# Stream blocks that follow each other are fetched in pairs, one 1 MB transfer for two 512 KB blocks

### What is the reference?

```python
def rms_norm(x, g):
    y = x * lax.rsqrt(jnp.mean(x * x, axis=-1, keepdims=True) + EPS)
    return y * g

h = rms_norm(x, g_mix)                    # x: 512 x 2048, float32
proj = h @ w_in                           # w_in: 2048 x 12288
q_a, k_a, v_a, z_a, q_b, k_b, v_b, z_b, g_a, g_b = jnp.split(proj, split_at, axis=-1)
y_a = moba_attention(q_a, k_a, v_a, rel_bias) * silu(z_a)   # 8 heads x 128, own and past blocks of 256
y_b = retention(q_b, k_b, v_b) * silu(z_b)                  # 8 heads x 128, decaying causal mask
merged = sigmoid(g_a) * (y_a @ w_a) + sigmoid(g_b) * (y_b @ w_b)
x = x + merged @ w_out
x = x + sigmoid(rms_norm(x, g_ple) @ w_ple_gate) * (p @ w_ple_proj)
return rms_norm(x, g_final)
```

### What does the change do?

Two neighbouring blocks of the queue, both of the kinds "own", "fold" or "val" and not among the last 4, get two neighbouring slots (an even one and the next) and one transfer of 8 KB per partition; the host lays such two blocks side by side in memory, row by row. The transfer waits until both slots are empty, and the steps of both blocks wait for its one semaphore. Where no pair of slots is free, the planner holds the pair back if at least AT_HAND blocks have been given a slot and not been read, and else gives the first block a slot of its own. Single blocks take slots without a free neighbour first. The blocks, their order, and TensorE's steps stay.

```diff
+SINGLE_BEGIN, SINGLE_END = 0, 4
+AT_HAND = 10
...
+PAIR_SLOTS = [*range(0, NAT_SLOT, 2), TURN_SLOT, CTX_SLOT, GATE_SLOT, DECAY_SLOT]
+OTHER_HALF = {**{slot: slot + 1 for slot in PAIR_SLOTS}, **{slot + 1: slot for slot in PAIR_SLOTS}}
...
-    lands, highs = {}, {}
+    lands, highs, leads = {}, {}, {}
...
+    pairable = {e[1] for e in queue[SINGLE_BEGIN:len(queue) - SINGLE_END] if e[0] in ("own", "fold", "val")}
+    eaten = set()
...
+            if s in pairable and len(queue) > 1 and queue[1][1] in pairable:
+                second = queue[1][1]
+                at = {place[0]: place for place in fits if place[0] not in until or used_at[second] < until[place[0]]}
+                whole = [slot for slot in at if slot in PAIR_SLOTS and slot + 1 in at]
+                if whole:
+                    first = min(whole, key=lambda slot: max(free.index(at[slot]), free.index(at[slot + 1])))
+                    leads[s] = second
+                    for block, slot in ((s, first), (second, first + 1)):
+                        queue.pop(0)
+                        free.remove(at[slot])
+                        lands[block] = at[slot]
+                    continue
+                if len(set(lands) - eaten) >= AT_HAND:
+                    return
             if not fits:
                 return
+            slots = {place[0] for place in free}
+            place = min(fits, key=lambda p: (0 if p[0] not in OTHER_HALF else 1 if OTHER_HALF[p[0]] not in slots else 2,
+                                             free.index(p)))
             queue.pop(0)
-            free.remove(fits[0])
-            lands[s] = fits[0]
+            free.remove(place)
+            lands[s] = place
...
+            eaten.add(e[1])
...
+LANDS, HIGHS, LEADS = share_slots()
+LEAD_OF = {second: first for first, second in LEADS.items()}
+
+W_QUEUED = [e for e in QUEUE if e[0] in BLOCKS and e[0] != "xT"]
+W_NUMBER = {e[1]: w for w, e in enumerate(WEIGHTS)}
+W_AT = {e[1]: n * P * STEP for n, e in enumerate(W_QUEUED)}
+
+LANDINGS = {s: 1 + sum(LANDS[t][0] == LANDS[s][0] and t not in LEAD_OF for t in before) for before, s in
...
+    def pair_slots(base, size, firsts):
+        over_pairs = overlay(base, size)
+        for first in firsts:
+            pairs[first] = over_pairs(f"pair{first}", [P, 2 * STEP])
...
+    pair_slots(x_at, 4 * STEP * NAT_SLOT, range(0, NAT_SLOT, 2))
...
         def raw_of(s):
+            if s in LEADS:
+                return pairs[LANDS[s][0]][:, 0:STEP]
+            if s in LEAD_OF:
+                return pairs[LANDS[s][0] - 1][:, STEP:]
             return raw[LANDS[s][0]][:, :]
 
         def landing(s):
-            return raw_landed[LANDS[s][0]], 16 * LANDINGS[s]
+            lead = LEAD_OF.get(s, s)
+            return raw_landed[LANDS[lead][0]], 16 * LANDINGS[lead]
...
+            def weights_at(s, blocks):
+                return w_stream[W_AT[s]:W_AT[s] + blocks * P * STEP].rearrange("(p c) -> p c", c=blocks * STEP)
+
             for e in QUEUE:
                 kind = e[0]
                 if kind in BLOCKS:
                     s = e[1]
+                    if s in LEAD_OF:
+                        continue
                     slot_empty(LANDS[s][1])
+                    if s in LEADS:
+                        slot_empty(LANDS[LEADS[s]][1])
+                        semaphore, _ = landing(s)
+                        sp.dma_start(pairs[LANDS[s][0]][:, :], weights_at(s, 2)).then_inc(semaphore, 16)
+                        continue
                     if kind == "xT":
                         src = x_t[e[2]]
                     else:
-                        src = w_stream[W_OF[(kind,) + e[2:]]]
+                        src = weights_at(s, 1)
...
-    return blocks
+    stream, at = np.empty(len(WEIGHTS) * P * STEP, np.float32), 0
+    for e in W_QUEUED:
+        s = e[1]
+        if s in LEAD_OF:
+            continue
+        members = [W_NUMBER[t] for t in ([s, LEADS[s]] if s in LEADS else [s])]
+        unit = np.concatenate([blocks[w] for w in members], axis=1)
+        stream[at:at + unit.size] = unit.reshape(-1)
+        at += unit.size
+    return stream
...
```

More of the change, by code:

```diff
@@ L404, in share_slots @@
     give()
-    return lands, highs
-LANDS, HIGHS = share_slots()
-LANDINGS = {s: 1 + sum(LANDS[t][0] == LANDS[s][0] for t in before) for before, s in
+    return lands, highs, leads
+LANDS, HIGHS, LEADS = share_slots()
[4 more added lines that the diff above has]
+LANDINGS = {s: 1 + sum(LANDS[t][0] == LANDS[s][0] and t not in LEAD_OF for t in before) for before, s in
             ((order[:i], s) for order in [[e[1] for e in QUEUE if e[0] in BLOCKS]] for i, s in enumerate(order))}
@@ L481, in hybrid_block @@
     slots, raw = [], []
+    pairs = {}
+    def pair_slots(base, size, firsts):
+        over_pairs = overlay(base, size)
+        for first in firsts:
+            pairs[first] = over_pairs(f"pair{first}", [P, 2 * STEP])
     def landing_slots(base, size, count):
@@ L526, in hybrid_block @@
     landing_slots(k_at + 10 * KIB, 8 * KIB, 2)
+    pair_slots(k_at + 10 * KIB, 8 * KIB, [TURN_SLOT])
     landing_slots(q_at, 4 * KIB, 1)
@@ L529, in hybrid_block @@
     landing_slots(ctx_at, 8 * KIB, 2)
+    pair_slots(ctx_at, 8 * KIB, [CTX_SLOT])
     landing_slots(gates_at, 8 * KIB, 2)
+    pair_slots(gates_at, 8 * KIB, [GATE_SLOT])
     landing_slots(ple_at, 4 * KIB, 1)
@@ L533, in hybrid_block @@
     landing_slots(decay_at, 8 * KIB, 2)
+    pair_slots(decay_at, 8 * KIB, [DECAY_SLOT])
     landing_slots(table_at, 4 * KIB, 1)
```

### What did one profiled run look like?

The page is one execution under the profiler, slowest core; times in us unless marked ns, Lnnn a source line. Parts: engine busy times, 40 slices in busy tenths (PEclk is TensorE's granted clock), DMA queues, the critical chain, the costliest instruction groups (busy, mean ns, idle before and its releaser), DMA issues.

```text
span 494.0 us, 7308 instructions; the slowest of 8 cores (491.2 to 494.0 us)
## 1 busy us (share of the span) xinstructions
PE 458.0 (93%) x3058; PEld 277.7 (56%) x3058; DVE 148.8 (30%) x231; ACT 146.5 (30%) x244; POOL 29.7 (6%) x37
## 2 busy tenths in 40 slices
PE   0999999799999998999999989999999899999964
PEld 0756564464555554777666527888888433333422
DVE  2637443862422327422331282000000102011012
ACT  4415437522321333223321144223332300001012
POOL 4500200062000000000000000000000000000000
PEclk9999999999999999999999999999999999999999
DMA  7999999999999999999999999999999999999992
GB/s 209 340 339 320 330 336 325 342 319 336 324 329 335 332 334 331 327 333 327 336 328 332 330 336 320 335 333 334 318 335 335 327 337 338 338 315 341 339 318 81
DMA packets 44504, 159.01 MB, mean 322 GB/s; under 512 B 5252, under 2 KB 5510, under 8 KB 44472
## 3 DMA queue, kind: packets, MB, share of 16 engines
q1 hardware_dynamic: 44312, 158.34, 97.1%
q10 hardware_dynamic: 160, 0.21, 0.1%
HBM read 157.99 MB, written 0.54 MB: 321 GB/s over the span
## 4 chain that ended last, share of the span: by engine, by line
PE 82%; DVE 6%; DMA 5%; ACT 4%; issue 2%; SPq 0%; DVEq 0%; ACTq 0%
PE bank L839 33%; PE bank L829 12%; PE bank L830 12%; PE bank L831 11%; PE bank L976 6%; DMA raw<-in_w_stream 4%; PE bank L920 2%; PE bank L1010 2%; DMA cols_sb<-in_cols 1%; DVE slot L1344 1%; PE bank L983 1%; ACT k_swap L1243 1%; DVE slot L1338 1%; PE bank L840 1%; ACT slot L1151 1%
## 5 line engine op out<-in xcount | busy, mean ns | idle before, releaser
L840 PE MATMUL bank<-raw,h 128*64 128x512 f32 x256 | 117.3, 597 | 0.0
L839 PE MATMUL bank<-raw,h 128*64 128x512 f32 x256 | 117.3, 597 | 0.0
L829 PE MATMUL bank<-slot,slot 128*128 128x512 f32 x128 | 52.6, 411 | 15.8 <-DVE slot L1344 15.8
L839 PEld LDWEIGHTS bank<-raw,h 128*64 128x64 f32 x256 | 32.2, 137 | 59.0 <-issue 59.0
L1338 DVE SCALAR_TENSOR_TENSOR slot<-raw,cols_sb,slot 128x512 fp32r<-128x512 f32 x48 | 36.1, 793 | 61.5 <-ACT slot L1146 61.4
L830 PE MATMUL bank<-slot,slot 128*128 128x512 f32 x128 | 51.0, 398 | 0.0
L831 PE MATMUL bank<-slot,slot 128*128 128x512 f32 x128 | 50.8, 397 | 0.0
L1146 ACT ACTIVATE slot<-raw,cols_sb 128x512 fp32r<-128x512 f32 x48 | 32.0, 715 | 59.8 <-PE bank L831 53.4
L1344 DVE TENSOR_TENSOR slot<-raw,slot 128x1024 fp32r<-128x1024 f32 x24 | 30.8, 1282 | 57.9 <-ACT slot L1151 57.2
L829 PEld LDWEIGHTS bank<-slot,slot 128*128 128x128 f32 x128 | 24.6, 192 | 31.2 <-issue 24.0
L1279 ACT ACTIVATE ctx_sb<-bank,cols_sb 128x512 f32<-128x512 f32 x32 | 22.0, 688 | 55.1 <-PE bank L831 55.1
(11 more groups left out here) (171 smaller groups left out, 603.4 us busy)
## 6 DMA issues: line engine op xcount, KB each, us to landing
raw<-in_w_stream SPq DMA_DIRECT2D x291, 512.0 KB, 18.7
raw<-in_x_t SPq DMA_DIRECT2D x8, 512.0 KB, 15.2
raw<-in_w_stream SPq DMA_DIRECT2D x2, 256.0 KB, 17.8
out<-ple SPq DMA_DIRECT2D x1, 320.0 KB, 2.5
turn_sb<-in_c_turn SPq DMA_DIRECT2D x2, 128.0 KB, 16.5
table<-bias_row SPq DMA_DIRECT2D x8, 32.0 KB, 11.4
out<-ple ACTq DMA_DIRECT2D x1, 192.0 KB, 2.8
onehot<-in_c_onehot SPq DMA_DIRECT2D x1, 66.0 KB
```

Source lines behind the costliest of these rows:

```text
L829: pe.matmul(acc, st_hi, mv_hi, start=first, stop=False)
L839: pe.matmul(acc[0:OWN, :], st, left, start=first, stop=last)
L840: return pe.matmul(acc[OWN:P, :], st, right, start=first, stop=last)
```

### What were the times without the change?

| what | value |
|---|---|
| median of 3 runs | 496.54 us (495.86 to 515.2) |
| profiled execution, its own time | 496.07 us |
| its span on the slowest core (core 6) | 494.0 us |
| spans of the 8 cores | 491.2 to 494.0 us |
| granted TensorE clock, mean per core | 0.989 to 0.998 |
| TensorE matmul busy (PE) | 458.0 us, 93% |
| VectorE, ScalarE busy | 148.8 us (30%), 146.5 us (30%) |
| DMA | 159.01 MB in 44504 packets, mean 322 GB/s |

### Faster or slower?

The edit cost 0.56% of the run time.

With the change the kernel takes 499.13 us (median of 10 runs) against 496.49 us for the kernel before (median of 10 runs beside them). The ratio is 1.0056, with a 95% interval of 1.0044 to 1.0068: slower by half a per cent, 2.6 us, and clear of noise. The profiled execution took 498.08 us, with a span of 496.0 us on the slowest core, again core 6.

The account below looks back on a forecast made before the run. The prediction took the weight stream to bound the kernel from start to end, with TensorE close behind. It summed 496.5 us less 2 us of stream plus 2 us for gaps and late starts to about 496.5 us, range 487 to 506.

Parts of the forecast that it names:

- about 2 us back from longer rows: Over the 482 us of weight stream: fewer transfers and packets give back 0 to 1%, about 2 us.
- about 2 us lost to slots that must be empty together: Pairs sent only when the second slot is empty: 2 us added for gaps and late starts of TensorE.
- the weight stream: Start to end: DMA engines busy 97.1% of the span, last transfer landing at 485.2 us, 8.8 us of work after.
- looks to me like a limit on bytes rather than on packets: Full stretches at 332 to 334 GB/s: bytes set the rate, so only 0 to 1% of 482 us returns.
- its way to a faster kernel: Each packet: a fixed 10 ns, half saved, 5 of 196 ns, 12 us off: 485 us; over 2% faster 0.12.
- losing two or three leaves the DMA engines fed nearly everywhere: Blocks on their way, twelve and at the least nearly six: two or three fewer still feed the engines nearly everywhere.
- its way to a slower kernel: Around long steps the queue runs dry, some ten places losing 1.57 us each, 16 us: 512 us; over 2% slower 0.15.

### Why the prediction of no change was wrong

The forecast was no change at all, as the sum of two small terms: about 2 us back from longer rows, and about 2 us lost to slots that must be empty together. Measured was 499.13 against 496.49 us, ratio 1.0056 (1.0044 to 1.0068).

The main cause of the slowdown is that the paired stream runs dry where slots come free slowly, above all between 345 and 365 us: there SyncE waited 19.5 of 20 us for the slots of the next pair, and the share of the DMA engines' time in use fell from 1.01 to 0.71 (0.67 to 0.77 over the eight cores). The time lay inside the range of 487 to 506 us, and the sum was near only because two errors had opposite signs: by the bytes moved both terms were several times larger than forecast, and they can't be added up as if each stood alone.

What bounds the kernel, as forecast: the weight stream. It was right. The end moved with the last landing: 485.2 us before and 487.2 us with the change, with 8.8 us of work behind it in both.

The gain was mis-sized. The step that failed was that a share of 1.00 at a nearly constant rate "looks to me like a limit on bytes rather than on packets", so that 0 to 1% would come back. In full stretches the rate rose from 330 to 340 GB/s (200 to 250 us) and from 334 to 343 (400 to 450 us), some 3%; over the eight cores it rose from 330-332 to 338-346 and from 332-335 to 340-344. An engine moves 4,096 B in 4,096 / (334/16) = 196 ns before and 8,192 B in 8,192 / (343/16) = 382 ns after: 10 ns less than two packets of 4 KB. That is the fixed part of 10 ns in a packet which the prediction priced as its way to a faster kernel and left out of its sum. That it is the row, and not the smaller number of transfers or catching up behind a dry place, was shown three times. With the same 133 transfers of 1 MB but rows of 4 KB the rate was 328 and 331 GB/s in those stretches. Of two kernels with 73 pairs each on one chip, the one with rows of 4 KB moved 333 to 335 GB/s over its eight cores from 300 to 350 us, the one with rows of 8 KB 338 to 345. And with 73 pairs and no dry place ahead, rows of 8 KB moved 334 to 341 GB/s over the eight cores from 250 to 300 us, where the kernel before moved 329 to 333.

The Trainium skill, page "DMA: Bandwidth & Descriptors", section "Why small descriptors are slow (HBM only)", states a fixed cost of about 3 cycles for each packet inside a DMA engine on trn2. The direction agrees with the trace; the 10 ns per packet saved here are more than 3 cycles at the 850 MHz that the page gives for the fabric, an estimate of 3.5 ns. The measurement decides. The Trainium skill's page "HBM Reference", section "Specifications (TRN2)", gives about 358 GB/s per core as the share of memory bandwidth where both cores of a pair stream. The 50 us stretches read here agree with it as a ceiling: the highest, with rows of 8 KB, was 346 GB/s.

The loss was mis-sized more. The step that failed was "losing two or three leaves the DMA engines fed nearly everywhere". Between 345 and 365 us the transfers of the kernel before landed 16.3 us after their issue (median; 12.7 at the least), those of the changed kernel after 7.6 us: 8.7 us less on the way, which is five to six blocks of 1.57 us and not two or three. A single wait for slots lasted up to 8.6 us there, longer than what had been sent could fill. So the stream ran dry: on the slowest core the DMA shares were 0.84 (110 to 120 us), 0.75 (180 to 190), 0.71 (345 to 365) and 0.98 (365 to 390), where before they were 1.01, 1.01, 1.01 and 0.99. By rates it lacks 31 GB/s x 10 us + 104 x 10 + 84 x 20 + 17 x 25 = 3.5 MB, which at 334 GB/s is 10.3 us. The stream ended only 2.0 us later, so the faster rows gave back about 8.3 us. Counted directly, the stretches 0 to 110, 120 to 180, 200 to 345 and 390 to 475 us moved 2.5 MB more, or 7.5 us; both are estimates. That is the account of the two traces: some 8 us gained, some 10 us lost, a stream 2.0 us longer and a span 2.0 us longer (494.0 to 496.0 us), of the 2.6 us between the medians. The prediction had named dry places at the long steps as its way to a slower kernel, at 16 us, and left them out of its sum.

Three kernels bear on the cause.

- Pairs left out where the stream had run dry (73 of 133 kept) took 493.65 us, where the kernel before took 498.68 us (median) on the same chip; the share at 110, 180 and 345 us was back at 1.00 to 1.02. That is one execution, but five dies whose clock was granted in full agree: their slowest cores ended at 491.2 to 493.3 us, those of 17 dies of the kernel before at 494.6 to 498.0 us. So the sign of the change turns with the dry places, and the gain of the long rows comes through without them. That holds for a clock granted nearly in full: at 0.88 to 0.92 this kernel took 529.48 us against 527.70 us.
- The kernel before with 9 ring slots instead of 13, without a single pair, took 501.7 and 503.0 us there, and moved 13.0 MB instead of 14.9 MB from 345 to 390 us. The planner's tally shows why this is comparable: with pairs it has on average 23.5 blocks given out and not yet read, with 9 ring slots 23.0, before 27.0. So a shortage of slots is enough to cost this much. The rival, that joint landing and the wait for the second slot cost the time by themselves, is not needed for it. Against a cost of the joint landing stands that TensorE was as busy in every stretch up to 450 us as before, and that the work behind the last landing was 8.8 us in both. The 9-slot kernel kept a share of 0.99 to 1.00 at 180 us, however. Pairs with rows of 4 KB had 0.92 to 0.99 there and pairs with rows of 8 KB 0.75 to 0.97, so the waits for two slots together and the faster rows both seem to add to that dry place; this was not taken apart.
- Pairs with rows of 4 KB had a ratio of 1.0045 (1.0028 to 1.0062), no better and no worse than the full change as far as the intervals tell. Without the gain of the rows, 1.013 to 1.025 had been expected. So the pairs alone cost about the 2 us of the forecast, but that is luck, as the engines were not fed (a share of 0.78 to 0.90 at 345 to 365 us over the eight cores); and the 2 us that were to come back from longer rows didn't arrive, though the rate rose by more than forecast. A slower stream arrives later at the slots that TensorE hasn't emptied, and loses less there. Gain and loss are not two independent terms. What the stream wins ahead of a place where slots are short is waited away at it, and what is won behind the last such place can reach the end.

From 390 to 475 us the changed kernel moved 341 GB/s instead of 334, an estimate of 1.8 us won behind the last dry place. Whether that reached the end stays open: the times with rows of 4 KB and of 8 KB at a full clock came from two chips, and where they stood side by side, at a clock of 0.88 to 0.92, the stream wasn't full even with 73 pairs (shares of 0.81 to 0.90 from 200 to 250 us).

### What carries over to other kernels?

When a transfer stream is the limit, price a larger transfer twice: what longer rows do to the rate in full stretches, and how many blocks fewer the slots hold when they are given out in pairs. Read the second one where the consumer is slowest, by SyncE's waits, the time from issue to landing and the DMA share in stretches of 5 to 20 us, not by a median over the kernel. Don't cancel the two against each other: a faster stream only waits longer at a place where slots are short. In this kernel it paid to use the larger transfers where slots were plenty and single blocks where they were short, as long as TensorE's clock was granted nearly in full.

### What had not been expected of the hardware

- Rows of 8 KB instead of 4 KB are worth some 3% of rate with all eight cores streaming: 343 against 334 GB/s, or 10 ns less for 8 KB on one DMA engine.
- The packets under 512 B fell from 5252 to 3124, that is 16 for each of the 133 transfers saved. With rows of 4 KB the same 3124 were counted and the rate didn't rise, so these small packets cost nothing that can be seen.
- Where TensorE's clock was granted mostly at 0.86 to 0.94, the kernel before took 535.81 us, and the medians of kernels that differ by up to 2% elsewhere came within 0.3% of each other, since a die at 0.87 to 0.88 mostly ended last. The cores at 0.92 to 0.94 still told them apart: 513.0 us before, 512.0 with 73 pairs, 519.9 with 133 pairs of 4 KB rows and 520.0 with 9 slots. The span of each core beside its granted clock shows what the time of the slowest core hides.
